# Requesting the experts' down matrices in ScalarE's DMA ring

## What was changed

Down matrices 3 to 31 of both layers are no longer requested by SP but by ScalarE, at the end of its turn n, after the copy and the store of expert n - 1, and behind a wait for the same down product. Down matrices 0 to 2 are still requested by SP in the stages ahead. ScalarE's loop runs one round less, and its last turns are written out, so that those without a request can leave it out.

```diff
-        def staggered(eng, first, turn, last):
+        def staggered(eng, first, turn, last, loops=LOOPS):
...
-            with eng.Fori(0, LOOPS) as i:
+            with eng.Fori(0, loops) as i:
...
-            before = rows_of(eng, LOOPS * S)
-            for n in range(LOOPS * S + 1, E):
+            before = rows_of(eng, loops * S)
+            for n in range(loops * S + 1, E):
...
-            def down(n, q):
-                sp.wait_ge(d_used, n + 1)
-                w.load(sp, "d", n + S, q)
-
             gate_up(0, 0)
             AHEAD = (E - S - 1) // S
             with sp.Fori(0, AHEAD) as i:
                 for q in range(S):
                     gate_up(i * S + (q + 1), (q + 1) % S)
-                    down(i * S + q, q)
-            for n in range(AHEAD * S, E - S):
-                if n + 1 < E - S:
-                    gate_up(n + 1, (n + 1) % S)
-                down(n, n % S)
+            for n in range(AHEAD * S + 1, E - S):
+                gate_up(n, n % S)
...
                 if follow:
                     x_copy(n + 1, (q + 1) % S)
                 rows_out(n - 1, qb, ib, before)
+                if not isinstance(n, int) or n - 1 + S < E:
+                    act.wait_ge(d_used, n)
+                    w.load(act, "d", n - 1 + S, qb)
 
             x_copy(0, 0)
-            staggered(act, first, turn, rows_out)
+            staggered(act, first, turn, rows_out, LOOPS - 1)
```

## What the kernel has to compute

```python
MOE_EXPERTS, MOE_TOPK, MOE_HIDDEN, MOE_BLOCK = 32, 2, 512, 128

def hier_moe(h, group_w, group_b, expert_w, expert_b, w_gate, w_up, w_down):
    ...
    xin = h[row_tok].reshape(n_blocks, MOE_BLOCK, d)

    def expert_block(args):
        xb, e = args
        return (jax.nn.silu(xb @ w_gate[e]) * (xb @ w_up[e])) @ w_down[e]

    yb = lax.map(expert_block, (xin, block_e)).reshape(n_rows, d)
    ...
```

## Where the time went without the edit

| | before |
|---|---|
| time, median of 3 (lowest to highest) | 1989.86 us (1988.77 to 1990.26) |
| profiled execution: its own time / its span | 1985.21 us / 1982.8 us |
| busy: TensorE, VectorE, ScalarE, GpSimd | 1710.8, 788.9, 411.0, 263.4 us |
| mean granted TensorE clock | 0.93 of full speed |
| bytes moved by DMA | 559.92 MB |
| SP's queue (q1) / ScalarE's queue (q10) | 519.55 MB / 18.36 MB |
| down matrices, median from issue to landing | 33.9 us (42 of them) and 32.7 us (22) |

### Its profile

One profiled execution on the slowest core, in us unless ns is written; L12 is line 12 of the kernel. 1 busy time (PEld: TensorE's weight loads), 2 busy tenths in 40 slices (PEclk: granted clock), 3 DMA queues, 4 the chain that ended last, 5 costly groups with the idle time before them and its releaser, 6 DMA issues. The chain is left out here.

```text
span 1982.8 us, 26424 instructions
## 1 busy us (share of the span) xinstructions
PE 1710.8 (86%) x9052; PEld 879.3 (44%) x9053; DVE 788.9 (40%) x1326; ACT 411.0 (21%) x778; POOL 263.4 (13%) x380
## 2 busy tenths in 40 slices
PE   5999999898999799996669999999978799755555
PEld 2454445655445344443346455555533344333332
DVE  3787795755212111111135347775432111211213
ACT  3204644110001101111123145553100000000002
POOL 1113541200101000000023410000011000000101
PEclk8999999999899899998779999999989899877777
DMA  9976665334699999999972010003569999999994
GB/s 371 345 286 238 224 230 206 118 136 188 266 383 404 418 420 418 414 417 410 425 299 92 0 76 31 1 1 101 224 252 406 412 415 413 415 415 417 420 414 173
DMA packets 104198, 559.92 MB, mean 282 GB/s; under 512 B 21780, under 2 KB 41968, under 8 KB 64568
## 3 DMA queue, kind: packets, MB, share of 16 engines
q1 hardware_dynamic: 90304, 519.55, 65.7%
q0 software_dynamic: 7744, 20.98, 3.0%
q10 hardware_dynamic: 6072, 18.36, 2.4%
HBM read 523.19 MB, written 40.91 MB: 284 GB/s over the span
## 5 line engine op out<-in xcount | busy, mean ns | idle before, releaser
L2339 PE MATMUL exp_gps<-home_pieces,all_hT 128*32 128x256 f32 x672 | 105.9, 485 | 88.5 <-DMA home_pieces<-in_moe_w_up 82.1
L690 PE MATMUL abp_ps<-home_pieces,all_hT 128*128 128x512 f32 x384 | 168.8, 596 | 0.0
L2510 DVE TENSOR_TENSOR all_hT<-all_hT,exp_ups 64x512 f32<-64x512 f32 (+1 forms) x30 | 20.7, 690 | 343.4 <-PE exp_ups L2352 180.9
L2508 DVE TENSOR_TENSOR all_hT<-all_hT,exp_ups 64x256 f32<-64x256 f32 x34 | 14.4, 425 | 271.1 <-ACT all_hT L2441 262.0
L2356 PE MATMUL exp_gps<-home_pieces,all_hT 128*64 128x512 f32 x176 | 88.8, 663 | 31.8 <-DMA home_pieces<-in_moe_w_up 29.2
L690 PEld LDWEIGHTS abp_ps<-home_pieces,all_hT 128*128 128x128 f32 x384 | 71.7, 190 | 96.9 <-issue 95.4
L2339 PEld LDWEIGHTS exp_gps<-home_pieces,all_hT 128*32 128x32 f32 x672 | 46.5, 138 | 136.9 <-issue 122.7
L2343 PE MATMUL exp_ups<-home_pieces,all_hT 128*32 128x256 f32 x672 | 106.0, 485 | 1.3 <-issue 1.3
L2299 POOL COPY exp_idx<-all_tok 128x1 int32 (+1 forms) x58 | 10.4, 180 | 696.7 <-DVEq L2499 696.7
L1600 PE MATMUL att_sc<-mlakv_KT,home_pieces 96*128 96x384 f32 x256 | 99.0, 510 | 2.5 <-PEq L76 1.7
L2339 PE MATMUL exp_gps<-moew_wg,all_hT 128*32 128x256 f32 x416 | 62.3, 459 | 40.3 <-DMA moew_wu<-in_moe_w_up 36.9
(11 more groups left out here) (474 smaller groups left out, 3195.8 us busy)
## 6 DMA issues: line engine op xcount, KB each, us to landing
home_pieces<-in_moe_w_gate SPq DMA_DIRECT2D x42, 2048.0 KB, 29.4
home_pieces<-in_moe_w_up SPq DMA_DIRECT2D x42, 2048.0 KB, 34.4
home_pieces<-in_moe_w_down SPq DMA_DIRECT2D x42, 2048.0 KB, 33.9
moew_wg<-in_moe_w_gate SPq DMA_DIRECT2D x22, 2048.0 KB, 28.4
moew_wu<-in_moe_w_up SPq DMA_DIRECT2D x22, 2048.0 KB, 34.8
moew_wd<-in_moe_w_down SPq DMA_DIRECT2D x22, 2048.0 KB, 32.7
all_X<-in_ada_w SPq DMA_DIRECT2D x30, 1024.0 KB, 7.1
home_pieces<-in_ada_w SPq DMA_DIRECT2D x17, 1024.0 KB, 13.9
```

The costliest lines, as they stand in the source:

```text
L690: last = nc.tensor.matmul(ps[i % RB][:], hT[:, kk, what * P:(what + 1) * P], w[n % S][:, kk, :], start=(kk == 0), stop=(kk == KD - 1))
L2339: last_g = nc.tensor.matmul(gps[j * Q:(j + 1) * Q, 0:HC], x[:, k, 0:Q], w.g[q][:, k, j * HC:(j + 1) * HC], start=(k == 0), stop=(k == KD - 1))
```

## Measured

The kernel now needs 0.52% more time.

| | before | after |
|---|---|---|
| time, median of 5 (lowest to highest) | 1989.86 us (1985.86 to 1990.27) | 1999.52 us (1998.98 to 2000.9) |
| ratio, with its 95% interval | | 1.0052 (1.004 to 1.0063) |
| profiled execution: its own time / its span | 1985.21 / 1982.8 us | 2000.9 / 1998.7 us |

The change costs 9.7 us.

A forecast was written before the change was run, and what follows sets the result against it. The prediction took the stream of weights to bound both expert layers. It summed 1989.9 + 9.4 + 8.6 = 2007.9 us, took off 2 us for down matrices perhaps not fully ahead, and forecast 2006 us, between 1986 and 2013.

The forecast's parts named there:

- The sign: Whole kernel: the change makes it slower, by over 0.2% with chance 0.68.
- The step in the middle: Both expert layers: down matrices in their own ring run ahead, and the backlog gathers in SP's ring; no separate size.
- the forecast ends: End of each layer: the last expert's gate and up matrices land last, adding 9.4 us (second) and 8.6 us (first).
- The bound: Both expert layers: the stream of weights, with the DMA engines busy without a break at 418 GB/s while TensorE waits.
- 9.4 and 8.6 us: Second and first layer's end: time from first gate product to the end of the transposed hidden rows' copy, nothing hiding it.
- The forecast's own mechanism: Layer ends: gate and up matrices land last, so product, activation and transposes follow the stream, 9.4 and 8.6 us.
- the sum: Whole kernel: 1989.9 + 9.4 + 8.6 = 2007.9 us, less 2 us because down matrices may not get fully ahead.
- The rival that two rings would feed the DMA engines better and save 9 us: Two stretches of about 480 us: a per cent more rate, down matrix still last, 1981 us; faster by over 0.2%: 0.12.

## Looking back

### Why the prediction was right in its time and wrong in its mechanism

The forecast was 2006 us, slower, with a range from 1986 to 2013; 1999.5 us was measured. The sign and the range held. The step in the middle did not, so that the time fell within the range partly by luck: the forecast ends came about in neither layer, and another cost stood in their place.

**What bounds the kernel.** The forecast said that both expert layers are bound by the stream of weights, so that a change of order can only act at the ends. The bound held: the DMA engines have a share of 1.01 in both kernels between 600 and 1000 us. The ends are most of the cost, but not all of it, as the stream itself took longer too. A lag of TensorE in the middle of a layer is mostly caught up: when ScalarE requested only the down matrices 3 to 17, TensorE was 16 us behind in the middle of the first layer and 3.9 us at its last expert, and the kernel took 3.9 us more than before instead of 9.7.

**Which matrices fall behind: the step that failed.** The forecast said that in its own ring a down matrix would run ahead, and the backlog would gather in SP's ring with the gate and up matrices. It was the other way. Requests for gate matrices landed after 14.6 us instead of 29.4, those for down matrices after 37.6 instead of 33.9, and TensorE's long waits moved from up to down matrices. The forecast took no account of the size of the packets. Where both rings have work they share the packets, and not the bytes: from 1510 to 1550 us of the kernel after SP's ring moved 687 packets with 9.98 MB and ScalarE's ring 689 with 4.86 MB. A down matrix is read in runs of 8 KB and the others in runs of 16 KB, so an equal number of packets gives the down matrices about a third of the bytes. A third is just what they need, and ScalarE's ring also carries the stores of the results, so a backlog there is hardly worked off. (The totals over 400 us, 7199 and 8193 packets, don't show the sharing by themselves, as each expert needs 256 packets of weights from either ring.) Reading the down matrices in runs of 16 KB turned it round; the rows then lie in another order, so that the results are not the reference's, and the work is the same. In the same 40 us the rings moved 598 and 619 packets, TensorE waited for up matrices, a store of 128 KB in ScalarE's ring landed after 6.4 us instead of 29.0, and the time was 2005.8 us. The Trainium skill says in "DMA: Bandwidth & Descriptors", section "Queues, rings and completion order", that each DMA engine goes round the queues it has work for, a packet at a time. The traces agree with turns of that kind, if one run of 8 or 16 KB, which is what they count as a packet, is taken for a turn.

ScalarE's ring doesn't have to fall behind, though. With ScalarE requesting only the down matrices 18 to 31, TensorE waited for down matrices in the first layer (24.7 and 16.1 us in all, in the two kinds of buffers), but in the second layer no wait for one was longer than 1.6 us and the long ones were for up matrices. Why the two layers differ no run shows.

**The ends.** The forecast added 9.4 and 8.6 us because the gate and up matrices of the last expert would land last, with their product, silu and transposes behind them. In the kernel after they didn't land last, and yet what lies behind the stream grew, in the second layer from 10.8 to 15.0 us. The down matrix of expert 28 came late and held up everything behind it in TensorE's order. From its landing TensorE's work up to the last product took 23.8 us, longer than the 15 us that were left of the stream. Gaps in the stream add nothing to that: over its last 25 us the DMA engines had a share of 0.72 before and 0.79 after. The forecast's own mechanism came about in two other kernels. With down matrices in runs of 16 KB the kernel took 21.8 us more than with the same runs in one ring (1983.9 us), and what follows the stream in the second layer grew from 11.6 to 20.8 us, where the forecast had added 9.4. With only the down matrices 18 to 31 in ScalarE's ring TensorE's last wait in the second layer was for the last up matrix, at 1943.32, and the last down product started 10.9 us later, behind VectorE's copy.

**What wasn't in the sum.** With two rings in use the stream itself took 2.9 us longer in the second layer. The rate over 400 us was 413 and 411 GB/s instead of 416 and 414; 0.7% of 400 us is 2.9 us. With one ring and later down requests the rate was again 416 and 414, which speaks against mere scatter. With down matrices in 16 KB runs it was 414 and 416 instead of 418 and 417. But two rings alone don't bring it: with ScalarE requesting only the down matrices 18 to 31 the stretch from 1760 to 1900 us ran at 417 GB/s, as before, and in the kernel after at 410. What lowers the rate stays open. The Trainium skill's "DMA: Bandwidth & Descriptors", section "Issuing engines are not separate DMA queues", says that transfers started by different engines run on the same 16 DMA engines and save only issue time; the trace agrees, with no gain in rate.

**What could be ruled out.** The later moment at which ScalarE asks, behind its copies out of PSUM, is not the cost: with all requests in SP's ring and the down request delayed to that moment the kernel took 1990.1 us beside 1988.8, a ratio of 1.0007 whose interval (0.9998 to 1.0017) holds 1. Among the eleven largest entries of TensorE's waits in the kernel after none is for ScalarE, whose 29 more requests in each layer no run tested alone. The rival that two rings would feed the DMA engines better and save 9 us did not come about.

**The main cause.** The measured 9.7 us come from the way in which two rings serve the weights: the down matrices fall behind, TensorE's last long wait is for one of them, and a chain of 23.8 us follows it; a slightly lower rate adds to that. That the second ring and not the later request costs the time is shown by runs; how the time is made up is read from traces. Split by position: with ScalarE requesting only the first half of each layer's down matrices the kernel took 3.9 us more, with only the second half, which has the layer's end, 6.0 us. In the one pair of traces the two layers grew by 4.1 and 7.0 us; of the 7.0, 2.9 are the stream and 4.2 what follows it. How each half's cost divides between a lower rate and the end no run shows. Handing only the last three down matrices back to SP changed nothing (2000.4 us): in the second layer TensorE's last wait was still for the one before them, and the chain behind it took 22.0 us.

### What to carry to other kernels

Before a transfer is moved to another ring, count the packets of each ring and not the bytes: in these traces two busy rings shared about packet for packet, so the one with the smaller packets, or with the stores as well, is the first to suspect of falling behind. In a stage bound by a saturated stream, as here, one ring served in the order of need did better than each way of using two that was tried: a second ring moved no more bytes and took the order out of the program's hands. What such a change costs is decided at the end of the stream: look which transfer the consumer waits for last there, and how long a chain of work lies behind it.

### What the runs showed of the hardware that was not expected

- Runs of 16 KB instead of 8 KB for the down matrices alone, a third of the weights, in one ring, made the kernel 0.25% faster (1983.94 beside 1988.76 us, ratio 0.9975, 0.9964 to 0.9986); the rate rose from 416 and 414 to 418 and 417 GB/s.
- Two busy rings moved slightly less than one in each of two pairs, 413 and 411 instead of 416 and 414 GB/s, and 414 and 416 instead of 418 and 417; but over 140 us in which the ring with the smaller packets was less far behind (a store of 128 KB in it took 14.5 us there and 29.6 in the kernel after) they moved the same 417 GB/s as one.
- Where both rings had work they moved packets in equal numbers, within 4% over 40 us: 687 and 689 with 16 KB beside 8 KB, 598 and 619 with 16 KB in both.
- A small store behind a long backlog in its ring waits with it: 128 KB landed after 6.3 us before and after 29.0 us when down matrices shared ScalarE's ring.
